# Router and last projection chunk as 32-column weights on four column groups, and another queue for the projection's weights

### What is the reference?

```python
# layer 0: one input projection for both mixers, 3,984 columns
h = x * (1.0 + scale) + shift
z = h @ ab_w_in[i]                       # RW_COLS = 1920, GD_COLS = 4*512 + 16
ya = rwkv7_bidir(z[..., :RW_COLS], ...)
yb = gated_deltanet_bidir(z[..., RW_COLS:], ...)   # its last 16 columns: a and b, per head and direction
mixed = jnp.concatenate([ya, yb], axis=-1) @ ab_w_out[i]
# both layers: close the mixer, then route
x = layer_norm(ALPHA * x + (1.0 + gate) * mixed, ln_g[layer, 0], ln_b[layer, 0])
h = x * (1.0 + scale) + shift
scores = jax.nn.sigmoid((t @ router_w).astype(f32))      # t = h by token; 1024 x 32 weights, 32 experts
grouped = (scores + router_bias).reshape(T, N_GROUPS, EXPERTS_PER_GROUP)
# best group of 4 experts, top 2 inside it, gates normalised
```

### What does the change do?

The router's product of a tile takes the router matrix as weights (32 columns) and the 128 tokens as moving data. The eight depth steps go round four column groups of TensorE, so that each quarter of 32 output rows holds a partial sum; ScalarE copies the quarters to SBUF, and one product with a constant matrix adds them and gives the logits by token. The last chunk of the input projection is treated in the same way, with 32-column weights; its product with the constant stands in place of its transposes, and its copy on ScalarE is gone. The weights of the projection are loaded by the SP queue (chunks 0 and 1) and by ScalarE (from chunk 2 on); GpSimd keeps the powers. The scaling of the four key chunks moves from projection chunks 14 to 17 to chunks 22 and 23 on VectorE, with their stores. The constant "fold" moves ahead in the table of constants, so that the closing phases have it in their SBUF copy.

```diff
@@ -246,7 +246,7 @@
 
         FOLD_IN = {2 * u + 3: u for u in range(6)} | {25: 6, 27: 7, 29: 8, 31: 9}
         ROW_STORE = {2 * u + 2: u for u in range(6)} | {24: 6, 26: 7, 28: 8, 30: 9}
-        KEY_STORE = range(CONV0 + 4, CONV0 + 8)
+        KEY_STORE = {GATE0 - 2: (0, 1), GATE0 - 1: (2, 3)}
         UNIT_LOAD = {2 * u - 3: u for u in range(2, 8)} | {23: 8, 25: 9}
 
         def rows_of(t):
@@ -295,6 +295,8 @@
                 load_x(7)
                 load_piece(2)
                 load_piece(3)
+                for c in range(2):
+                    sp.dma_start(w[:, c], w_dram[:, :, column_of(c):column_of(c) + P]).then_inc(w_loaded[c], 16)
                 load_x(8)
                 load_x(9)
                 load_unit(0)
...
                         sp.wait_ge(cb_ready, c + 1)
                         sp.dma_start(zf[(c - LOW0) * P:(c - LOW0 + 1) * P, :], cb[:, c % 2]).then_inc(zf_stored[c - LOW0], 16)
                     store(c)
-                    if c in KEY_STORE:
-                        n = c - KEY_STORE[0]
+                    for n in KEY_STORE.get(c, ()):
...
@@ -375,8 +376,13 @@
                         for k in range(KC):
                             if c == 0:
                                 pe.wait_ge(ht, KC * g + k + 1)
-                            mm = pe.matmul(zbank[j][g][:, 0:n], w[:, j, k, :], hT[:, k, t0:t0 + n],
-                                           start=k == 0, stop=k == KC - 1)
+                            if c < AB0:
+                                mm = pe.matmul(zbank[j][g][:, 0:n], w[:, j, k, :], hT[:, k, t0:t0 + n],
+                                               start=k == 0, stop=k == KC - 1)
+                            else:
+                                part = 32 * (k % 4)
+                                mm = pe.matmul(zbank[j][g][part:part + 32, 0:n], w[:, j, k, 0:32], hT[:, k, t0:t0 + n],
+                                               start=k < 4, stop=k >= 4, skip_group_check=True, tile_position=(0, part))
                         mm.then_inc(z_mm, 1)
                         if g == 0 and c in FOLD_IN:
                             fold_unit(c, FOLD_IN[c])
...
@@ -417,7 +423,15 @@
                 for c in range(1, CHUNKS):
                     project(c)
                     turn(c - 1)
-                turn(CHUNKS - 1)
+                pe.wait_ge(t_ev, 3 * AB0)
+                for g, (t0, n) in enumerate(GR):
+                    pe.wait_ge(z_ev, 3 * AB0 + g + 1)
+                    if g == 2:
+                        pe.wait_ge(t_ev, 3 * AB0 + 1)
+                    for t in range(n // P):
+                        at = PAD + t0 + t * P if g < 2 else SAMPLE0 + t * P
+                        mm = pe.matmul(tbank[g][:, 16 * t:16 * t + 16], z[:, AB0 % 2, at:at + P], fold[:, 0:16], start=True, stop=True)
+                    mm.then_inc(tr_mm, 1)
 
             @block.scalar
             def _(act):
...
@@ -436,6 +450,10 @@
                         act.wait_ge(xt, KC * g + k + 1)
                         act.activation(hT[:, k, t0:t0 + n], bank[(KC * g + k) % XB][:, 0:n], ACT.Copy).then_inc(raw, 1)
 
+                def load_w(c):
+                    n = P if c < AB0 else 4 * GD_H
+                    act.dma_start(w[:, c % 2, :, 0:n], w_dram[:, :, column_of(c):column_of(c) + n]).then_inc(w_loaded[c % 2], 16)
+
                 def evacuate(c):
                     j = c % 2
                     if c > 1:
@@ -445,6 +463,8 @@
                         act.wait_ge(z_mm, 3 * c + g + 1)
                         start = PAD + GR[g][0] if g < 2 else SAMPLE0
                         act.activation(z[:, j, start:start + n], zbank[j][g][:, 0:n], ACT.Copy).then_inc(z_ev, 1)
+                    if c + 2 < CHUNKS:
+                        load_w(c + 2)
 
                 def turned(c):
                     j = c % 2
...
@@ -494,9 +514,11 @@
                 in_place(LOW0 + 2, ACT.Sigmoid, 14)
                 evacuate(AB0)
                 turned(LOW0 + 2)
-                act.wait_ge(zf_stored[1], 16)
-                from_z(AB0, ACT.Copy, 8)
-                turned(AB0)
+                act.wait_ge(stored[AB0 % 2], 16 * (AB0 // 2))
+                for g, (t0, n) in enumerate(GR):
+                    act.wait_ge(tr_mm, 3 * AB0 + g + 1)
+                    act.activation(tb[:, AB0 % 2, t0 // P:(t0 + n) // P, 0:16], tbank[g][:, 0:n // 8].rearrange("p (t f) -> p t f", f=16),
+                                   ACT.Copy).then_inc(t_ev, 1)
 
             @block.vector
             def _(dve):
...
@@ -648,8 +670,9 @@
                         if CONV0 + 2 <= c < CONV0 + 6:
                             key_sums(c - CONV0 - 2)
                         head_scale(c - 1)
-                        if CONV0 + 2 <= c < CONV0 + 6:
-                            key_scale(c - CONV0 - 2)
+                    if c >= GATE0 - 2:
+                        for n in (2 * (c - GATE0) + 4, 2 * (c - GATE0) + 5):
+                            key_scale(n)
                     if c == CONV0:
                         unit_row(5)
                     if c >= GATE0 - 3:
...
@@ -673,21 +696,12 @@
 
             @block.gpsimd
             def _(pool):
-                for c in range(CHUNKS):
-                    n = P if c < AB0 else 4 * GD_H
-                    if c < 2:
-                        pool.wait_ge(piece_l[c + 1], 16)
-                    else:
-                        pool.wait_ge(z_mm, 3 * (c - 2) + 3)
-                    pool.dma_start(w[:, c % 2, :, 0:n], w_dram[:, :, column_of(c):column_of(c) + n]).then_inc(w_loaded[c % 2], 16)
-                    h = c - CONV0 - 2
-                    if 0 <= h < 2 * GD_H:
-                        pool.wait_ge(norm_in, h + 2)
-                        pool.tensor_tensor(rn[:], rn[:], power[:, 0:TILES], ALU.pow).then_inc(rooted, 1)
-                    n = h - 1
-                    if 0 <= n < 4:
-                        pool.wait_ge(kn_in, n + 1)
-                        pool.tensor_tensor(kn[:, n], kn[:, n], power[:], ALU.pow).then_inc(kn_root, 1)
+                for h in range(2 * GD_H):
+                    pool.wait_ge(norm_in, h + 2)
+                    pool.tensor_tensor(rn[:], rn[:], power[:, 0:TILES], ALU.pow).then_inc(rooted, 1)
+                for n in range(4):
+                    pool.wait_ge(kn_in, n + 1)
+                    pool.tensor_tensor(kn[:, n], kn[:, n], power[:], ALU.pow).then_inc(kn_root, 1)
 
 
 
...
@@ -2220,9 +2236,12 @@
                 def router(i):
 
                     pe.wait_ge(h_ev, i + 1)
+                    if i > 0:
+                        pe.wait_ge(quarter_ev, i)
                     for k in range(KC):
-                        mm = pe.matmul(bank[6][:, E * i:E * (i + 1)], hT[:, i % 2, k, :], rw[:, k, :], start=k == 0, stop=k == KC - 1)
-                    mm.then_inc(lg, 1)
+                        mm = pe.matmul(bank[6][quad(k % 4), W:W + P], rw[:, k, :], hT[:, i % 2, k, :], start=k < 4, stop=k >= 4,
+                                       skip_group_check=True, tile_position=(0, 32 * (k % 4)))
+                    mm.then_inc(quarter_mm, 1)
                     if layer:
                         if i > 0:
                             pe.wait_ge(b_ev, 2 * i)
...
@@ -2236,6 +2255,11 @@
                         mm = pe.transpose(bank[k // 4][:, (k % 4) * P:(k % 4 + 1) * P], hT[:, i % 2, k, :], ident)
                         if k % 4 == 3:
                             mm.then_inc(b_tr, 1)
+
+                def fold_quarters(i):
+
+                    pe.wait_ge(quarter_ev, i + 1)
+                    pe.matmul(bank[6][:, E * i:E * (i + 1)], quarter[:, i % 2], cf[:, CONST["fold"]], start=True, stop=True).then_inc(lg, 1)
 
                 if layer == 0:
                     gate_product(0)
...
@@ -2252,6 +2276,8 @@
                         router(s - 2)
                     if have(s):
                         project(s, 1)
+                    if have(s - 2):
+                        fold_quarters(s - 2)
                     if have(s + 1):
                         turn_cat(s + 1)
                     if have(s - 1):
...
@@ -2335,6 +2361,12 @@
                     act.wait_ge(lg, hi)
                     act.activation(sc[:, 0, lo * E:hi * E], bank[6][:, lo * E:hi * E], ACT.Exp, scale=-1.0).then_inc(sg, 1)
 
+                def quarters(i):
+                    act.wait_ge(quarter_mm, i + 1)
+                    if i > 1:
+                        act.wait_ge(lg, i - 1)
+                    act.activation(quarter[:, i % 2], bank[6][:, W:W + P], ACT.Copy).then_inc(quarter_ev, 1)
+
                 def rows_back(i):
                     j = i % 2
                     if i > 1:
...
@@ -2351,10 +2383,13 @@
                     if have(s - 1):
                         norm_rows(s - 1)
                     if s == NT:
+                        quarters(s - 2)
                         exp_logits(1)
                     if have(s + 2):
                         squares(s + 2)
                     if have(s - 2):
```

(12 more changed lines are left out.)

### What did one profiled run look like?

How to read it: one execution, slowest core, us unless ns; L and a number is a source line. 1 busy time by engine, 2 the same in 40 slices (tenths; PEclk the granted TensorE clock), 3 DMA queues, 4 the chain that set the end, 5 groups by cost and what they waited for, 6 DMA issues and landing times. The chain is left out here.

```text
span 3466.9 us, 43748 instructions
## 1 busy us (share of the span) xinstructions
PE 3031.9 (87%) x15760; PEld 1798.1 (52%) x15760; DVE 1931.3 (56%) x4050; ACT 1257.9 (36%) x3042; POOL 534.0 (15%) x492
## 2 busy tenths in 40 slices
PE   8999899859999977985996999969968899699985
PEld 4555455437777766883554444434434345444442
DVE  3887767469999936994874000155357545400016
ACT  1112122236666635764751212222256523112223
POOL 0000410011111111210001110011056500010005
PEclk9999999979999968997997999989999999799997
DMA  8444234251111112424525999843234343599976
GB/s 278 166 152 152 63 91 164 86 177 49 59 56 50 48 48 73 163 92 139 180 96 183 390 390 367 318 146 134 73 133 136 108 129 110 185 389 362 366 283 224
DMA packets 366632, 590.10 MB, mean 170 GB/s; under 512 B 49190, under 2 KB 259158, under 8 KB 366314
## 3 DMA queue, kind: packets, MB, share of 16 engines
q1 hardware_dynamic: 293784, 353.71, 31.2%
q0 software_dynamic: 34560, 123.41, 10.0%
q10 hardware_dynamic: 38100, 110.51, 8.2%
HBM read 460.26 MB, written 127.30 MB: 169 GB/s over the span
## 5 line engine op out<-in xcount | busy, mean ns | idle before, releaser
L378 PE MATMUL inp__bank<-inp__hT,inp__w 128*128 128x512 f32 (+1 forms) x1536 | 564.7, 527 | 12.5 <-DMA inp__w<-in_ab_w_in_dram 11.6
L2761 PE MATMUL moe__bank<-kept__weights,moe__xT 128*128 128x512 f32 x1024 | 457.1, 599 | 19.9 <-DMA kept__weights<-in_moe_w_up_dram 15.7
L378 PEld LDWEIGHTS inp__bank<-inp__hT,inp__w 128*128 128x128 f32 x1536 | 291.1, 192 | 269.7 <-issue 242.9
L2761 PEld LDWEIGHTS moe__bank<-kept__weights,moe__xT 128*128 128x128 f32 x1024 | 190.7, 191 | 244.5 <-issue 242.1
L2208 PE MATMUL close__bank<-kept__weights,kept__catT 128*128 128x512 f32 x640 | 286.6, 602 | 17.1 <-ACT kept__catT L2311 7.5
L2879 DVE TENSOR_TENSOR moe__hid<-moe__sg,moe__bank 128x256 f32<-128x256 f32 x64 | 27.0, 421 | 485.2 <-ACT moe__sg L2822 485.2
L2778 PE MATMUL moe__bank<-moe__wdn,moe__hidT 128*128 128x512 f32 x512 | 230.4, 593 | 2.9 <-ACT moe__hidT L2826 2.9
L3175 PE MATMUL cq__bank<-kept__w_in,cq__hT 128*128 128x512 f32 x480 | 211.6, 598 | 2.9 <-DVE cq__hT L3311 2.9
L2208 PEld LDWEIGHTS close__bank<-kept__weights,kept__catT 128*128 128x128 f32 x640 | 121.4, 193 | 164.0 <-issue 152.4
L447 ACT ACTIVATE inp__z<-inp__bank 128x512 f32<-128x512 f32 (+1 forms) x96 | 50.5, 526 | 414.9 <-PE inp__bank L378 414.9
L542 DVE SCALAR_TENSOR_TENSOR inp__acc_m<-inp__wv,inp__c_silu,inp__acc_m 128x1024 f32<-128x1024 f32 x140 | 179.7, 1284 | 4.5
(11 more groups left out here) (481 smaller groups left out, 5576.2 us busy)
## 6 DMA issues: line engine op xcount, KB each, us to landing
kept__weights<-in_moe_w_gate_dram SPq DMA_DIRECT2D x64, 1024.0 KB, 8.8
kept__weights<-in_moe_w_up_dram SPq DMA_DIRECT2D x64, 1024.0 KB, 15.2
moe__wdn<-in_moe_w_down_dram ACTq DMA_DIRECT2D x64, 1024.0 KB, 8.3
inp__wv<-in_ada_w_dram SPq DMA_DIRECT2D x10, 4096.0 KB, 15.9
scratch_y_rows<-moe__y ACTq DMA_DIRECT2D x64, 512.0 KB, 8.7
scratch_zt<-inp__tb SPq DMA_DIRECT2D x32, 640.0 KB, 4.8
inp__w<-in_ab_w_in_dram POOLq DMA_DIRECT2D x31, 512.0 KB, 4.8
rwkv__rk<-scratch_zt SPq DMA_DIRECT2D x20, 512.0 KB, 3.8
```

The source lines that it names most:

```text
L378: mm = pe.matmul(zbank[j][g][:, 0:n], w[:, j, k, :], hT[:, k, t0:t0 + n], start=k == 0, stop=k == KC - 1)
L2761: mm = pe.matmul(bank[2 + j][:], xT[:, j, k, :], wgu[:, j, k].rearrange("p a n -> p (a n)"), start=k == 0, stop=k == KC - 1)
```

### What were the times without the change?

| | |
|---|---|
| time, median of three runs (range) | 3468.68 us (3467.02 to 3473.19) |
| the profiled execution's own time | 3468.75 us |
| its span | 3466.9 us |
| TensorE busy | 3031.9 us, 87% |
| VectorE / ScalarE / GpSimd busy | 56% / 36% / 15% |
| stretch 0 to 695 us (input projection): TensorE busy, granted clock | 645.40 us, 0.98 |
| stretch 1600 to 1860 us (closing phase, layer 0) | 213.28 us, 0.86 |
| stretch 2760 to 2990 us (closing phase, layer 1) | 195.32 us, 0.90 |

### What happened to the run time?

Run time went down by 1.2%.

The changed kernel takes 3430.32 us (median of four runs, 3419.42 to 3432.55), the kernel before 3470.93 (four runs): ratio 0.9882, 95% interval 0.9867 to 0.9897. It is faster by some 41 us, where 25 were forecast. The two profiled executions are 36.2 us apart; that of the changed kernel was the slowest of its four.

What follows compares the result with a forecast made beforehand. TensorE was taken to bound the input projection and the closings. Last chunk -13, loads -10, issues on ScalarE +6 and closings -8 summed to -25 us: 3444 us, range 3430 to 3459.

Steps and rivals of the forecast that it cites:

- moving the loads: Input projection: weight loads off GpSimd's queue, no longer behind its powers, return about 10 of 11.6 us of TensorE waits.
- The charge: Input projection: 29 load issues of 0.38 us on ScalarE before the copy cost 11 us if nothing overlaps; taken as 6.
- The loads' own gain: Input projection: about 10 us of TensorE's 11.6 us of waits returned, before the 6 us for issuing on ScalarE.
- The last chunk of the projection: End of input projection: four column groups bring its 17.2 us near 5; phase ends 12 us earlier, one copy less adds 1.
- two overlapping groups in the attention phase: Attention phase: 512-column products take 0.23 us each on two alternating groups, 0.44 at full width, so groups overlap.
- an activation, which was forecast too: End of input projection: the last chunk's transposes wait until about 664.2 us for the activation of the chunk before.
- The closings: Closing phases: 0.5 us a tile over 20 tiles is 10 us, less 2 behind the last tile: 8 us gained.
- the longer way behind the last tile: Closing phases: copy and fold behind the last tile cost 2 us.
- The router: Closing phases: 1.87 us a tile falls to some 0.9, limited by how fast 16 short pairs can be issued.
- the folding product: Closing phases: the product that adds the partial sums gives back 0.3 us of the router's gain in each tile.

### Why was the prediction wrong in size?

The direction and the places were right; the gain was 41 us instead of 25. The main cause of the measured outcome is in the input projection, which ends 30.3 us earlier in the profile. Most of that is the weight loads: they no longer stand behind GpSimd's powers, and the last chunk starts 17.7 us earlier. With the loads alone put back on GpSimd the kernel took 3442.25 us instead of 3430.32, TensorE waited 9.7 us for weights again, and the last chunk started 13.7 us later. With VectorE's scaling of the key chunks alone put back to where it was the last chunk started 4.0 us later, and the time, 3427.85 us, did not show it.

**The step that failed most: moving the loads was put at 10 us, less 6 for issuing them on ScalarE, so 4 in all; it brought 17.7 together with the moved scaling.** The prediction took the 0.38 us of an issue, 29 times, as time that holds up the copy behind it, 11 us at most, and charged 6. The charge came to nothing. An issue stands at 355.87 us on ScalarE's queue while the activation ahead of it, which copies out a product, runs from 355.86; the copy behind it starts 0.50 us after that activation's start, as in the kernel before. TensorE's wait for that copy is 11.8 us in both, and wherever no load is late the chunks of the projection take the same time from start to start in both, 18.81 us for a plain one. A duration on an engine's queue was read as a duration of the engine. The Trainium skill, page "DMA: Bandwidth & Descriptors", section "Issuing engines are not separate DMA queues", says that starting transfers from several engines at once saves only the sequencer's time to start them. In these traces the transfer changes little with the queue that starts it: a weight load lands 4.8 us (median) after its issue on GpSimd's queue and 4.0 on ScalarE's. What was won is the moment at which it is issued.

**The loads' own gain was under-sized**: 10 us forecast, 17.7 measured. The waits that the profile before shows, 11.6 us, are not the whole price. Behind the four waits the same 48 instructions took 18.95, 17.45, 19.03 and 19.15 us, where the changed kernel's take 17.35: 5.2 us more, with a mean granted clock of 0.92 behind the longest wait instead of 1.00. Moving the key scaling, which the prediction put at nothing, brought 4.0 us of the 17.7. In the kernel before, the powers ahead of a load waited for VectorE as well: the load of one chunk was issued 19.1 us or more after its buffer came free, and in 11.3 of these GpSimd waited for VectorE, in 7.8 it computed powers. VectorE in turn waited 3.5 us for each of four key powers. With the loads gone from GpSimd's queue but this scaling left in place, VectorE still fell behind: TensorE waited 1.6 us for one chunk's data, and the next chunk's products took 1.6 us longer.

**The last chunk of the projection was right**, with 32-column weights on four column groups and one copy less: 13 us forecast, 12.6 in the profile. Its old length was taken as 17.2 us and was 17.4. Products of about 5 us were forecast from two overlapping groups in the attention phase; they took 4.9, and from the chunk's start to the next transposes it took 5.4, as these waited 0.5 us for an activation, which was forecast too. With the last chunk alone put back to 128 columns the stretch from the chunk's start to the last store grew by 11.9 us and the kernel took 3439.89 us. The Trainium skill, page "TensorE: Matmul & The Clock Gate", section "Why this matters for your kernels", recommends this placing for narrow outputs and gives 2.38 times for three tiles of 32 by 512. Here four groups reach 7.03 / 1.92 = 3.7 times, which agrees with it in direction.

**The closings were under-sized**: 8 us forecast, 13.6 in the profile (8.0 and 5.6). The forecast was 10 for the tiles, less 2 for the longer way behind the last tile. The tiles up to the last projection product gave 10.2, but the agreement is partly luck. The router was put at 0.9 us, an estimate that no run shows, and the folding product at 0.3; from start to start they take 0.57 and 0.14, so a tile in the steady part gains 0.84 us instead of 0.5. Only thirteen tile periods are in that part, while the first two of the second closing took 3.7 us longer and the last tiles of the two closings gained 2.7 and 1.0. With all of the router's steps on one column group it took 1.87 us and the kernel 3449.3 us, so the gain is the overlap of the groups and not the narrower load.

The other part was a sign. From the last projection product to the first one-hot tile of the routing it is not 2 us longer in the two closings together but 3.4 shorter (36.9 to 35.9 and 38.3 to 35.9). The longer way does cost time: from the start of the last tile's router to the first one-hot the time is unchanged within 0.1 us, although that router takes 1.01 and 0.80 us instead of 3.36 and 3.14, so the copy and the fold take back some 2.3 us in each closing. The gain is ahead of it, mainly in the router of the tile before, 1.92 us and 3.36 us before and 1.01 and 0.58 after.

What stays open: the experts of layer 0 took 426.1 us in the one profile of the kernel before, 430.6 in that of the changed one, and 428.9 to 432.2 in the four with one thing put back. Whether the change gives back these few microseconds, or the profile of before was a quick one, was not told apart. The second closing's smaller gain goes with the clock, and was not tested: in the changed kernel's profile its first 40 us had 0.84 and 0.85, in that of before 0.91 and 1.00. In three kernels with the same closing code, and only the scaling, the loads or the last chunk put back, it took 211.7 to 214.4 us, against 214.7 in the changed kernel's profile.

### What carries over to other kernels?

A wait of TensorE costs more than its length where the clock falls behind it, so take the slower products into the sum. Keep loads that feed the critical engine out of a queue whose engine computes, or else price what stands ahead of them, and what that in turn waits for; an issue that runs beside an instruction sent ahead of it on the same engine was free here. Narrow weights paid here only with several column groups at once; on one group the same products, 1.87 us a tile, lost against the form with the tokens as weights, 1.70.

### What did the runs show of the hardware?

- A power of 10 elements a partition held GpSimd for 1.96 to 3.14 us, one of 20 elements for 4.70 us.
- A DMA issue of 0.38 us on ScalarE's queue ran at the same time as an activation of ScalarE, and the next copy started 0.50 us after that activation's start, with and without the issue.
- Four column groups in float32: sixteen instructions of 512 columns in 1.92 us against 7.03 at full width, and sixteen of 128 columns in 0.57 us against 1.87 on one group.
